# Gate and up products with both activation halves as one 512-column moving operand

### What does this kernel compute?

```python
def _dense_swiglu(h, w_in, w_out):
    gate, up = jnp.split(h @ w_in, 2, axis=-1)          # D_FF = 2816
    return (jax.nn.silu(gate) * up) @ w_out

def _moe_swiglu(h, router_w, router_b, w_in, w_out):
    ...                                                 # combine: weights of the top 2 of 8 experts
    gate, up = jnp.split(jnp.einsum('bld,edf->blef', h, w_in), 2, axis=-1)   # D_FF_EXPERT = 1408
    act = jax.nn.silu(gate) * up * combine.astype(h.dtype)[..., None]
    return jnp.einsum('blef,efd->bld', act, w_out)
```

### Which lines change?

The two halves of the activations become one tensor. For gate and up tiles alone, the high weight block multiplies both halves in one matmul of 512 columns, which fills a whole bank of PSUM; the low weight block adds its 256 columns to the first half of that bank. A tile of 256 hidden columns so takes two banks (0 and 1 for gate, 2 and 3 for up), where it took one. On the way out ScalarE copies the second half of the bank to SBUF and VectorE adds the first half to it, once for the gate, whose Silu then reads SBUF, and once for the up tile. VectorE's low split of tile n+3 now stands ahead of the up sum and the product of Silu and up, where it stood behind that product. Some small products move to bank 4.

```diff
-        HTH = sb("HTH", [P, KB, TOK], F32R)
-        HTL = sb("HTL", [P, KB, TOK], F32R)
+        HT = sb("HT", [P, 2, KB, TOK], F32R)
+        HTH, HTL = HT[:, 0, :, :], HT[:, 1, :, :]
...
+        LOWS = at(20480, "LOWS", [P, 2, 2, TOK])
+        UP = at(21504, "UP", [P, 2, TOK])
...
+            if kind in ("gate", "up"):
+                bank_of[n] = 0 if kind == "gate" else 2
+                last_in_bank[n] = held.get(kind)
+                held[kind] = n
...
+            def pair_product(n):
+
+                ready(n)
+                bank_free(n)
+                k, w = tile_width(n)
+                h, s = tile_view(WH, split_no[n] % 2, n), tile_view(WL, split_no[n] % 2, n)
+                for b in range(w // P):
+                    c = slice(b * P, (b + 1) * P)
+                    for kb in range(k):
+                        mm(PS[:, bank_of[n] + b, :], h[:, kb, c], HT[:, :, kb, :], start=kb == 0, stop=False,
+                           skip_group_check=True)
+                        last = mm(PS[:, bank_of[n] + b, 0:TOK], s[:, kb, c], HT[:, 0, kb, :], start=False, stop=kb == k - 1,
+                                  skip_group_check=True)
+                last.then_inc(tile_done, 1)
...
@@ ScalarE @@
             def pair(l, i, e):
...
                 make_hi(n + 2)
                 act.wait_ge(tile_done, n + 1)
...
-                fn(SL[:, u % 2, 0:w // P, :], PS[:, bank_of[n], 0:w * 2].rearrange("p (b t) -> p b t", t=TOK), ACT.Silu)\
-                    .then_inc(act_read, 1)
+                fn(LOWS[:, 0, 0:nb, :], PS[:, bank_of[n]:bank_of[n] + nb, TOK:2 * TOK], ACT.Copy).then_inc(ev("low_half"), 1)
+                act.wait_ge(ev("gate_sum"), u + 1)
+                fn(SL[:, u % 2, 0:nb, :], SL[:, u % 2, 0:nb, :], ACT.Silu).then_inc(ev("silu"), 1)
                 make_hi(n + 3)
+                act.wait_ge(tile_done, n + 2)
+                fn(LOWS[:, 1, 0:nb, :], PS[:, bank_of[n + 1]:bank_of[n + 1] + nb, TOK:2 * TOK], ACT.Copy).then_inc(ev("low_half"), 1)
...
                 act.wait_ge(ev("hidden"), u + 1)
...
-                fn(AH[:, o:o + w // P, :], SL[:, u % 2, 0:w // P, :], ACT.Copy).then_inc(ev("pair_hi"), 1)
+                fn(AH[:, o:o + nb, :], SL[:, u % 2, 0:nb, :], ACT.Copy).then_inc(ev("pair_hi"), 1)
                 act.wait_ge(ev("pair_hi"), u + 1)
...
@@ VectorE @@
             def pair(l, i, e):
...
-                dve.wait_ge(act_read, read_no[n])
+                first = lambda m: PS[:, bank_of[m]:bank_of[m] + nb, 0:TOK]
+                sl, up = SL[:, u % 2, 0:nb, :], UP[:, 0:nb, :]
+                make_lo(n + 2)
+                dve.wait_ge(ev("low_half"), 2 * u + 1)
+                tt(sl, first(n), LOWS[:, 0, 0:nb, :], ALU.add).then_inc(ev("gate_sum"), 1)
+                dve.wait_ge(ev("gate_sum"), u + 1)
+                dve.sem_inc(dve_read, 1)
+                dve.wait_ge(ev("silu"), u + 1)
                 if l % 2 == 1:
...
-                dve.wait_ge(tile_done, n + 2)
-                tt(SL[:, u % 2, 0:nb, :], SL[:, u % 2, 0:nb, :],
-                   PS[:, bank_of[n + 1], 0:w * 2].rearrange("p (b t) -> p b t", t=TOK), ALU.mult).then_inc(ev("hidden"), 1)
+                    steps(tt(sl, sl, cb, ALU.mult))
+                make_lo(n + 3)
+                dve.wait_ge(ev("low_half"), 2 * u + 2)
+                steps(tt(up, first(n + 1), LOWS[:, 1, 0:nb, :], ALU.add))
+                steps.wait()
+                dve.sem_inc(dve_read, 1)
+                tt(sl, sl, up, ALU.mult).then_inc(ev("hidden"), 1)
                 dve.wait_ge(ev("hidden"), u + 1)
-                dve.sem_inc(dve_read, 1)
-                make_lo(n + 3)
                 dve.wait_ge(ev("pair_hi"), u + 1)
                 o = (0 if l % 2 == 0 else 11 * (e % 2)) + 2 * i
```

More of the change, by code:

```diff
@@ L454, in build @@
         for kind, l, i, e in tiles:
-            reader.append({"ada": "dve", "in": "act" if i >= 14 else "dve", "gate": "act", "up": "dve"}.get(kind))
+            reader.append({"ada": "dve", "in": "act" if i >= 14 else "dve", "gate": "dve", "up": "dve"}.get(kind))
         read_no = [sum(r == reader[n] for r in reader[:n + 1]) for n in range(NT)]
@@ L459, in build @@
         for n, (kind, l, i, e) in enumerate(tiles):
-            if reader[n]:
+            if kind in ("gate", "up"):
+                bank_of[n] = 0 if kind == "gate" else 2
+                last_in_bank[n] = held.get(kind)
+                held[kind] = n
+            elif reader[n]:
                 bank_of[n] = u % 2
@@ L466, in build @@
         pair_no = {t: u for u, t in enumerate(pairs)}
-        def act_reads_through(l):
-            return read_no[max(n for n, t in enumerate(tiles) if t[0] == "gate" and t[1] == l)]
         def dve_reads_through(l):
@@ L688, in params @@
                 pe.wait_ge(param_in, NPARAM * (l + 1))
-                pe.transpose(PS[:, 3, 0:NROW], PROW[:, :], IDENT[0:NROW, 0:NROW]).then_inc(ev("paramT"), 1)
+                pe.transpose(PS[:, 4 if l else 3, 0:NROW], PROW[:, :], IDENT[0:NROW, 0:NROW]).then_inc(ev("paramT"), 1)
+            def pair_product(n):
[11 more added lines that the diff above has]
+                last.then_inc(tile_done, 1)
             def ada(l, j, part, parts):
@@ L1028, in router @@
                 for g in range(G):
-                    o = PS[:, 2, g * NE:(g + 1) * NE]
+                    o = PS[:, 4, g * NE:(g + 1) * NE]
                     mm(o, ONES[:, :], RBIAS[0:1, :], start=g == 0, stop=False, skip_group_check=True)
@@ L1041, in spread @@
                 for g in range(G):
-                    last = pe.transpose(PS[0:NE, 3, g * T:(g + 1) * T], CMB[:, g, :], IDENT[:, :])
+                    last = pe.transpose(PS[0:NE, 4, g * T:(g + 1) * T], CMB[:, g, :], IDENT[:, :])
                 last.then_inc(ev("router_ps"), 1)
@@ L1060, in _ @@
                     l, i, e = a
-                    product(number["gate", l, i, e], HTH, HTL)
-                    product(number["up", l, i, e], HTH, HTL)
+                    pair_product(number["gate", l, i, e])
+                    pair_product(number["up", l, i, e])
                     if l % 2 == 1 and (i, e) == (0, 0):
@@ L1078, in _ @@
                     if e == (0 if l % 2 == 0 else NE - 1):
-                        pe.wait_ge(act_read, act_reads_through(l))
                         pe.wait_ge(dve_read, dve_reads_through(l))
@@ L1321, in router @@
                 act.wait_ge(ev("router_ps"), 2)
-                fn(CTT[:, :], PS[0:NE, 3, 0:TOK], ACT.Copy).then_inc(ev("combT_copied"), 1)
+                fn(CTT[:, :], PS[0:NE, 4, 0:TOK], ACT.Copy).then_inc(ev("combT_copied"), 1)
                 act.wait_ge(ev("router_ps"), 3)
@@ L1327, in pair @@
                 n = number["gate", l, i, e]
+                u = pair_no[l, i, e]
+                k, w = tile_width(n)
+                nb = w // P
                 make_hi(n + 2)
                 act.wait_ge(tile_done, n + 1)
[L1330 to L1334, removed]
-                fn(SL[:, u % 2, 0:w // P, :], PS[:, bank_of[n], 0:w * 2].rearrange("p (b t) -> p b t", t=TOK), ACT.Silu)\
-                    .then_inc(act_read, 1)
+                fn(LOWS[:, 0, 0:nb, :], PS[:, bank_of[n]:bank_of[n] + nb, TOK:2 * TOK], ACT.Copy).then_inc(ev("low_half"), 1)
+                act.wait_ge(ev("gate_sum"), u + 1)
+                fn(SL[:, u % 2, 0:nb, :], SL[:, u % 2, 0:nb, :], ACT.Silu).then_inc(ev("silu"), 1)
                 make_hi(n + 3)
+                act.wait_ge(tile_done, n + 2)
+                fn(LOWS[:, 1, 0:nb, :], PS[:, bank_of[n + 1]:bank_of[n + 1] + nb, TOK:2 * TOK], ACT.Copy).then_inc(ev("low_half"), 1)
                 if i == 0 and l % 2 == 1 and e >= 2:
@@ L1421, in params @@
                 dve.wait_ge(ev("paramT"), l + 1)
-                steps(dve.tensor_copy(PT[:, :], PS[:, 3, 0:NROW]))
+                steps(dve.tensor_copy(PT[:, :], PS[:, 4 if l else 3, 0:NROW]))
                 steps.wait()
@@ L1811, in router @@
                 dve.wait_ge(ev("router_ps"), 1)
-                lg = PS[:, 2, 0:G * NE].rearrange("p (g e) -> p g e", g=G)
+                lg = PS[:, 4, 0:G * NE].rearrange("p (g e) -> p g e", g=G)
                 steps(dve.tensor_reduce(SM[:, :, 0:1], lg, AX.X, ALU.max))
@@ L1855, in pair @@
                 n = number["gate", l, i, e]
-                make_lo(n + 2)
                 u = pair_no[l, i, e]
@@ L1859, in pair @@
                 nb = w // P
-                dve.wait_ge(act_read, read_no[n])
+                first = lambda m: PS[:, bank_of[m]:bank_of[m] + nb, 0:TOK]
[6 more added lines that the diff above has]
+                dve.wait_ge(ev("silu"), u + 1)
                 if l % 2 == 1:
                     cb = CB[:, e:e + 1, :].broadcast_to([P, nb, TOK])
-                    steps(tt(SL[:, u % 2, 0:nb, :], SL[:, u % 2, 0:nb, :], cb, ALU.mult))
-                    steps.wait()
-                dve.wait_ge(tile_done, n + 2)
-                tt(SL[:, u % 2, 0:nb, :], SL[:, u % 2, 0:nb, :],
```

(8 more changed lines are left out.)

### What did one profiled run look like?

One profiled execution on the slowest core, in us unless ns is written; L12 is line 12 of the kernel. 1 busy time (PEld: TensorE's weight loads), 2 busy tenths in 40 slices (PEclk: granted clock), 3 DMA queues, 4 the chain that ended last, 5 costly groups with the idle time before them and its releaser, 6 DMA issues.

```text
span 2287.8 us, 30938 instructions
## 1 busy us (share of the span) xinstructions
PE 2015.5 (88%) x13189; PEld 1709.5 (75%) x13189; DVE 1135.6 (50%) x1458; ACT 759.8 (33%) x924; POOL 106.6 (5%) x161
## 2 busy tenths in 40 slices
PE   6789998898779997788988878789999999999996
PEld 2766666665669986666765657788988989899895
DVE  1635444336665546544444475544545545455454
ACT  1332222324134433322223332343433434343342
POOL 3011000000020000101001000000000000000000
PEclk9869989899989998779898999799999999999998
DMA  9403323324155553221232322246555555555552
GB/s 288 132 27 112 112 75 112 112 84 124 55 161 186 185 200 93 69 74 57 93 94 93 97 88 86 98 129 194 185 175 174 168 193 173 186 168 183 186 164 83
DMA packets 247417, 301.27 MB, mean 132 GB/s; under 512 B 8427, under 2 KB 224080, under 8 KB 247152
## 3 DMA queue, kind: packets, MB, share of 16 engines
q1 hardware_dynamic: 240112, 286.28, 39.1%
q0 software_dynamic: 4192, 11.28, 1.6%
q10 hardware_dynamic: 2976, 1.73, 0.3%
HBM read 297.69 MB, written 1.57 MB: 131 GB/s over the span
## 4 chain that ended last, share of the span: by engine, by line
PE 78%; DVE 12%; ACT 4%; issue 4%; DMA 1%; ACTq 0%; DVEq 0%; SPq 0%
PE PS L665 13%; PE PS L666 12%; PE PS L667 12%; PE PS L708 6%; PE PS L995 5%; PE PS L996 5%; PE PS L997 5%; PE PS L833 2%; ACT WH L1106 2%; PE PS L830 2%; PE PS L783 2%; DVE WL L1387 2%; PE PS L851 1%; DVE WL L1396 1%; DMA WRING<-in_w_ada 1%
## 5 line engine op out<-in xcount | busy, mean ns | idle before, releaser
L665 PE MATMUL PS<-HTH,WH 128*128 128x256 f32 x2448 | 725.1, 296 | 81.2 <-DVE WL L1396 38.0
L1387 DVE TENSOR_TENSOR WL<-WRING,WH 128x2048 fp32r<-128x2048 f32 (+1 forms) x213 | 460.2, 2162 | 533.2 <-ACT WH L1106 530.8
L666 PE MATMUL PS<-HTL,WH 128*128 128x256 f32 x2448 | 707.2, 289 | 0.0
L667 PE MATMUL PS<-HTH,WL 128*128 128x256 f32 x2448 | 706.5, 289 | 0.0
L1106 ACT ACTIVATE WH<-WRING 128x2048 fp32r<-128x2048 f32 (+1 forms) x213 | 385.9, 1812 | 691.6 <-PE PS L667 443.8
L665 PEld LDWEIGHTS PS<-HTH,WH 128*128 128x128 f32 x2448 | 481.3, 197 | 103.8 <-issue 65.2
L666 PEld LDWEIGHTS PS<-HTL,WH 128*128 128x128 f32 x2448 | 482.2, 197 | 1.2 <-issue 0.5
L667 PEld LDWEIGHTS PS<-HTH,WL 128*128 128x128 f32 x2448 | 481.7, 197 | 0.0
L708 PE MATMUL PS<-WRING,CONDT 128*2 128x256 f32 x768 | 197.7, 391 | 5.7 <-DMA WRING<-in_w_ada 4.6
L995 PE MATMUL PS<-WH,AH 128*128 128x512 f32 x440 | 171.8, 391 | 13.9 <-DVE WL L1387 13.9
L996 PE MATMUL PS<-WH,AL 128*128 128x512 f32 x440 | 171.3, 389 | 0.0
(11 more groups left out here) (319 smaller groups left out, 2179.3 us busy)
## 6 DMA issues: line engine op xcount, KB each, us to landing
WRING<-in_exp_w_in SPq DMA_DIRECT2D x80, 1024.0 KB, 5.4
WRING<-in_w_ada SPq DMA_DIRECT2D x48, 1024.0 KB, 5.2
WRING<-in_w_in SPq DMA_DIRECT2D x42, 1024.0 KB, 5.4
WRING<-in_exp_w_out SPq DMA_DIRECT2D x40, 1024.0 KB, 5.0
WRING<-in_ffn_w_in SPq DMA_DIRECT2D x22, 1024.0 KB, 5.1
WRING<-in_ffn_w_out SPq DMA_DIRECT2D x11, 1024.0 KB, 4.9
WRING<-in_w_o SPq DMA_DIRECT2D x8, 1024.0 KB, 5.0
WRING<-in_exp_w_in SPq DMA_DIRECT2D x16, 512.0 KB, 3.8
```

Of the source, the lines that this page charges most:

```text
L665: mm(out, h[:, kb, c], hi[:, kb, :], start=kb == 0, stop=False)
L666: mm(out, h[:, kb, c], lo[:, kb, :], start=False, stop=False)
L667: last = mm(out, s[:, kb, c], hi[:, kb, :], start=False, stop=kb == k - 1)
L1387: tt(WL[:, m % 2, 0:k * w], WRING[:, n % RING, 0:k * w], WH[:, m % 2, 0:k * w].bitcast(F32), ALU.subtract)\
```

### What were the times without the change?

| | |
|---|---|
| Time, median of 3 runs | 2284.32 us (2281.78 to 2293.54) |
| Profiled execution, own time | 2289.57 us |
| Its span in the profile | 2287.8 us |
| TensorE matmul, busy | 2015.5 us (88%), 13189 instructions |
| TensorE weight loads, busy | 1709.5 us (75%) |
| VectorE, busy | 1135.6 us (50%) |
| ScalarE, busy | 759.8 us (33%) |
| Mean granted clock of TensorE | 0.921 |
| Chain that ended last | TensorE 78%, VectorE 12%, ScalarE 4%, issue 4% |
| From 1440 to 2200 us, in the experts (760 us) | TensorE 714.05 us, VectorE 381.41 us, ScalarE 292.49 us, clock 0.97 |

### What happened to the run time?

The kernel now needs 2.2% more time.

| | before | after |
|---|---|---|
| Time, median of 4 runs | 2284.46 us (2281.78 to 2293.54) | 2338.65 us (2326.48 to 2345.2) |
| Ratio to the kernel before | | 1.0222, 95% interval 1.0191 to 1.0254 |
| Profiled execution, own time | 2289.57 us | 2336.79 us |
| Its span | 2287.8 us | 2334.9 us |

A forecast was written before the change was run, and what follows sets the result against it. The prediction took the serial loop of ScalarE and VectorE to set the pace. Some 7 us in the dense layer plus 2.8 us for each of 8 experts made about 30 us of loss: 2314 us, range 2293 to 2342 us.

The forecast's parts named there:

- one serial loop: Gate and up stage, ScalarE and VectorE: 12.1 us per full pair against TensorE's 11.0 us, about 0.7 us lost per pair.
- crossing: Hand-over between ScalarE and VectorE inside the loop: four per full pair, about 0.10 us each.
- The dense layer's loss: Dense feed-forward layer: some 7 us lost over its 11 pairs.
- An expert's loss: Experts' gate and up pairs: an estimated 2.8 us lost in each of 8 experts.
- the slack at an expert's start: Start of each expert: with the following down tiles, absorbs part of the loop's loss, leaving an estimated 2.8 us per expert.
- a lower clock from stalls: TensorE: stalls may lower its granted clock and stretch the upper side of the range; no size given.
- The gain on TensorE: Gate and up products: a triple falls from 0.355 to 0.345 us, at most about 17 us over 1,760 triples.
- the prediction's other side: Gate and up hand-over: crossings and dependent starts overlap, loop fits under TensorE, about 14 us won, 2270 us; chance of faster 0.08.

### Why was the prediction right, and what it sized too small?

The change made the kernel 2.2% slower (2338.65 us after 2284.46; ratio 1.0222, 1.0191 to 1.0254). The prediction was slower, 2314 us, with 2293 to 2342 us as its range: the side and the range held, but it forecast 30 us of loss where 54 were measured.

**The main cause was the one it named.** In the changed order ScalarE and VectorE do a pair's work as one serial loop: high split, low split, gate's sum, Silu, next high split, low split, up sum, product, copy of the high half, and only then the next pair's high split. The prediction put that loop at 12.1 us for a full pair, by adding up the durations of its links and about 0.10 us for each crossing; the trace has 11.97 us, where a pair of the kernel before took 11.36 us, set by TensorE. From ScalarE to VectorE a crossing took 0.10 us as assumed (high split until 1744.53, low split from 1744.63 us); from VectorE to ScalarE it took 0.04 us (product until 1753.83, copy from 1753.87 us). Three runs show that the loop is the cause. With only two pieces of the hand-over moved (the up tile's low-half copy ahead of the next high split, the up sum and product ahead of the next low split), and every instruction of the change kept, a pair took 11.31 us and the kernel ran at 0.9968 (0.9950 to 0.9987) of the kernel before. With the wide product cut back into two narrow ones and the changed hand-over kept, the pair stayed at 11.97 us and the ratio at 1.0211. With one more 0.66 us step put into the loop, the pair grew by 0.66 us and the ratio to 1.0346.

**The instructions' order makes the loop, not their load.** ScalarE is busy 35% of the span and VectorE 52%. But each does its instructions in the order of its program, so the second high split waits behind a Silu that it has nothing to do with, and the up product waits behind a low split. In the reordered kernel the second high split still stands behind Silu, but the up product no longer waits for the low split, and the loop is shorter than TensorE's work on a pair: ScalarE waits 2.82 us a pair for TensorE. The Trainium skill ("TensorE: Matmul & The Clock Gate", section "Architectural detail: the array is 16× 32×32, not 1× 128×128") calls the queues of these two engines strict first in, first out; the trace agrees, with the second high split following Silu at 1748.10 us.

**The dense layer's loss was sized right**: some 7 us were forecast for its 11 pairs, and 6.8 us were measured (a pair 11.99 us, 11.36 before).

**An expert's loss was sized too small.** The prediction had about 0.7 us lost on a full pair, of which an expert has five, let the slack at an expert's start and the down tiles absorb part, and put down an estimate of 2.8 us for each of 8 experts, about 22 us. Between the two profiled executions, which lie 47 us apart, the experts lost 39.2 us. Two parts make that up. Windows of two experts of the kernel before and two of the kernel after (bounds us, length, busy times, then the granted clock, DMA share and GB/s), before:

```profile
1683.30:1779.80 96.50, 92.95 (x661) 87.29 (x661) 48.56 (x36) 37.44 (x30) 0.00 (x0) 1.00 0.58 180
1779.80:1877.70 97.90, 94.35 (x660) 88.70 (x661) 48.61 (x36) 37.55 (x31) 0.00 (x0) 0.98 0.55 178
```

and after:

```profile
1599.10:1699.00 99.90, 93.53 (x485) 78.65 (x485) 56.40 (x48) 44.05 (x43) 0.00 (x0) 1.00 0.54 174
...
1903.20:2006.30 103.10, 96.62 (x484) 81.00 (x485) 56.40 (x48) 44.04 (x43) 0.00 (x0) 0.97 0.53 169
```

Between experts at the full clock the loop costs 99.9 - 96.5 = 3.4 us, 0.6 more than forecast, some 27 us for 8. The rest is the clock. Behind some pauses TensorE runs for a short stretch at half of its 2.4 GHz. One in the kernel after, with the pause ahead of it, in the chain (start us, us, what):

```profile
1799.98 1.81 issue
1801.80 0.51 PE PS L703
1802.52 0.43 PE PS L703
...
1805.68 0.23 PE PS L703
```

From 1802.1 to 1805.3 us the granted clock is 0.50. Before, three of the seven experts behind the first have one such stretch (1.4 us longer: 97.9 against 96.5); after, six of the seven have one or two, ten together, and are up to 3.2 us longer than the one without. Summed over the seven the difference is 712.6 - 678.0 = 34.6 us (the first expert has the other 4.6), of which 7 x 3.4 = 23.8 us come at the full clock. The other 11 us or so fit seven more stretches at about 1.5 us each. The prediction named a lower clock from stalls as a risk at the upper side of its range, but put nothing into the sum for it; the measured time lies 3 us below that side, so the range held with little to spare, by this allowance and not by the sum. In the reordered kernel three of the seven experts have such a stretch, as before, and the granted clock of the experts is 0.97 again.

Where the 3.4 us arise shows in TensorE's waits, from 1683 to 1750 us before:

```profile
PE PS L665 <- ACT WH L1106: 2.2, 1, 2.2
PE PS L995 <- DVE WL L1387: 1.7, 1, 1.7
```

and from 1600 to 1672 us after (waiter, releaser, us in total, times, longest), the expert at the full clock without its first wait:

```profile
PE PS L1013 <- DVE WL L1405: 2.8, 1, 2.8
PE PS L703 <- DVEq L1883: 1.3, 3, 0.4
PE PS L703 <- DVEq L1892: 0.5, 1, 0.5
```

The 2.2 us are at the expert's start; nearly every expert of both kernels has such a pause, mostly 1.8 us. The wait ahead of the first down tile grew from 1.7 to 2.8 us, and four waits for the release of a gate or up bank are new, 1.8 us: 2.9 us of the 3.4; where the rest arises was not traced. The slack at an expert's start does absorb the loop's lag for the first two pairs, as forecast: TensorE's first wait for a bank comes with the third. But the down tiles absorb nothing. Their first product waits for what lag is left, and behind it TensorE goes from product to product (0.23 us each), so nothing is made up. That is the term that was sized too small: the five full pairs' 0.61 us make 3.05 us, and an expert lost 3.4.

**The gain on TensorE was smaller than forecast, and it made no difference.** The sum took a wide product as 0.227 us, as in the down tiles, and a wide and a narrow one together as 0.345 us. In the changed kernel's experts they took 0.355 us, no less than three narrow ones, and 0.347 us in the dense layer once the hand-over was reordered (11.09 us a pair by 32). In that order, with most of the loop's waits gone, the change brought 0.32% (0.13 to 0.50%), about 7 us, where the prediction's other side had 14 us; the best order was not looked for. The Trainium skill ("TensorE: Matmul & The Clock Gate", section "Wait — 56ns, not 53.3ns?") gives a bf16 product its columns by 2.4 GHz plus some 2.5 ns; by that the merging would bring an estimated 4 us over 1,760 groups. The trace does not show so small an extra: a product of 512 columns starts every 227 ns in the down tiles, 14 ns over 512 / 2.4 GHz.

### What carries over to other kernels?

When several engines share the work between two tiles, write down the loop of what must follow what, in the order of each engine's program, and compare its length with the pace of the engine that is to be kept busy: two engines at 35 and 52% set the pace here. A step that is added on the way out was free as long as the loop through it stayed shorter than that pace, even with a high split of the weights behind it; the same steps cost 2.2% or nothing by where two of them stood. Merging two products into a wider one saved only a product's overhead here, 8 ns a merged pair at best (0.355 to 0.347 us) and under 2 ns in the reordered kernel's experts (11.31 us by 32), as the columns stay the same.

### What was not expected?

A wide and a narrow product took two different times at the same full clock: starts 229 and 117 ns apart throughout the dense layer of the reordered kernel, but about half of them 240 and 121 ns apart in its experts and in both stages of the changed kernel, alternating from one weight block to the next. What decides between the two was not found.

The clock fell more often than expected, and the trace doesn't say why. Of the ten stretches at half clock in the seven experts after the change, four stand behind the 2.8 us wait ahead of the first down tile; before, with 1.7 us there, none does. The other six stand behind the pause ahead of an expert's first product, which is the same 1.8 us in both kernels; before, three did. The expert without a stretch has the same pause and the same waits, so a wait of this length doesn't always bring the clock down. The granted clock from 1440 to 2230 us fell from 0.97 to 0.95, worth about 11 us in these seven experts beside 23.8 us from the loop at the full clock.
